# A hybrid mLSTM and pooling layer on eight cores: input projection weights as f32 pieces, and readout and state update in three PSUM banks

## The diff under test

`w_in` is laid out by the host as five pieces of 128x4096 f32 (q, k, v, o, u: 512 columns each) and a small `w_gate` (8 gate columns). SP loads piece p into a staging buffer (two buffers: one in the place of `Wout`, one in that of the residual rows), between and behind the first four `w_ada` blocks; ACT casts the first four row groups of it to bf16, DVE the other four, at given places of their lists, and PE's projections wait for both halves (`win_ready`). `Wout` and the first residual rows are loaded once the buffers are free. PE forms `zv` of both chunks ahead of `zo` for tile 0. The reciprocal of silu becomes Ln and Exp on ACT. In PSUM, heads 0 to 2 of the readout are in bank 4, those of the update in bank 5, and head 3 of both in bank 6; bank 7 joins the rotation, which is then over four. ACT's readout copy waits for the update too and is done in two steps (head 3, heads 0 to 2); DVE's state step of head 3 waits for the first of them.

```diff
+CSRC = [CQ, CK, CV, CO, CU_]
...
-        numv = psum[:, 4:6, :].rearrange("p b (h c) -> p (b h) c", h=2)
-        cuv = psum[:, 6:8, :].rearrange("p b (h c) -> p (b h) c", h=2)
+        headv = lambda b, h: psum[:, b, 129 * h:129 * h + 129] if h < 3 else psum[:, 6, 129 * (b - 4):129 * (b - 4) + 129]
+        order = [0, 1, 2, 7, 3, 4, 5, 6]
-        rot = {"n": 0, "of": 3}
+        rot = {"n": 0, "of": 4}
...
-                b = rot["n"] % rot["of"]
+                b = order[rot["n"] % rot["of"]]
...
-            if (b in (4, 6)) and fixed is not None:
-                held[b + 1] = evicts
+            if fixed in (4, 5):
+                before = tuple(before) + tuple(held.get(6, ()))
+                held[6] = evicts
...
+            def win_ready(p):
+                w.wait_ge(*at("wia", p)); w.wait_ge(*at("wid", p))
...
             def upd(c):
-                take("P_CU", c, evicts=(("Cst", c, 3),), fixed=6)
+                if c > 0:
+                    w.wait_ge(*at("Cst", c - 1, 3))
...
-            zv(0, 0); zo(0, 0); zv(0, 1); zo(0, 1); zu(0, 0); zu(0, 1)
+            zv(0, 0); zv(0, 1); zo(0, 0); zo(0, 1); zu(0, 0); zu(0, 1)
...
+            def win_cast(p):
+                w.wait_ge(*at(f"ldw{p % 2}", p))
+                c = CSRC[p]
+                e.activation(out=Win[:, 0:4, c:c + 512], in_=stage[p % 2][:, 0:4, :], func=AF.Copy).then_inc(*up("wia", p))
...
-                w.wait_ge(*at("P_NUM", c))
+                w.wait_ge(*at("P_CU", c))
...
-                e.activation(out=nsb[:, j, :, :], in_=numv[:, :, 0:129], func=AF.Copy).then_inc(*up("ns", c))
+                e.activation(out=nsb[:, j, 3, :], in_=headv(4, 3), func=AF.Copy).then_inc(*up("ns", c, 3))
+                e.activation(out=nsb[:, j, 0:3, :], in_=psum[:, 4, 0:387].rearrange("p (h c) -> p h c", h=3), func=AF.Copy).then_inc(*up("ns", c))
...
+            def win_cast(p):
+                w.wait_ge(*at(f"ldw{p % 2}", p))
+                c = CSRC[p]
+                e.tensor_copy(out=Win[:, 4:8, c:c + 512], in_=stage[p % 2][:, 4:8, :]).then_inc(*up("wid", p))
...
                 for h in range(4):
+                    if h == 3:
+                        w.wait_ge(*at("ns", c, 3))
...
-            mod(2); modx(2); mod(3); modx(3); mod(0); modx(0); mod(1); modx(1)
+            win_cast(0); mod(2); modx(2); mod(3); modx(3); mod(0); modx(0); mod(1); modx(1)
...
-            e.dma_start(out=Win[:, :, 0:1024], in_=w_in[:, :, 0:1024]).then_inc(*up("c_win0", by=16))
-            e.dma_start(out=Win[:, :, 1024:2048], in_=w_in[:, :, 1024:2048]).then_inc(*up("c_win1", by=16))
-            e.dma_start(out=Win[:, :, 2048:ZCOLS], in_=w_in[:, :, 2048:ZCOLS]).then_inc(*up("c_win2", by=16))
...
+            w.wait_ge(*at("wia", 4)); w.wait_ge(*at("wid", 4))
             e.dma_start(out=Wout, in_=w_out[:, :, :]).then_inc(*up("c_wout", by=16))
...
+            def win(p):
+                if p >= 2:
+                    w.wait_ge(*at("wia", p - 2)); w.wait_ge(*at("wid", p - 2))
+                elif p == 1:
+                    w.wait_ge(*at("P_silT"))
+                e.dma_start(out=stage[p % 2].rearrange("p k n -> p (k n)"), in_=w_in[p]).then_inc(*up(f"ldw{p % 2}", p, by=16))
...
             ada(1)
+            win(0)
...
             ada(2); ada(3)
+            win(1); win(2)
             xload(1)
+            win(3); win(4)
```

More of the change, by code:

```diff
@@ L25 @@
 CQ, CK, CV, CO, CIG, CFG, CU_ = 0, 512, 1024, 1536, 2048, 2052, 2056
+CSRC = [CQ, CK, CV, CO, CU_]
+WSRC = np.concatenate([np.arange(c, c + 512) for c in CSRC])
 MODS = [2, 3, 0, 1, 4, 5, 6, 7, 8, 9, 10, 11]
@@ L112, in build_nc @@
     gT_in = dt_in("gT_in", [128, 16]); g_post = dt_in("g_post", [2, D])
-    w_in = dt_in("w_in", [128, 8, ZCOLS]); w_out = dt_in("w_out", [128, 8, D])
+    w_in = dt_in("w_in", [5, 128, 8 * 512]); w_gate = dt_in("w_gate", [128, 64]); w_out = dt_in("w_out", [128, 8, D])
     w_up = dt_in("w_up", [8, 128, 8 * 512]); w_down = dt_in("w_down", [8, 128, 4 * 1024])
@@ L194, in build_nc @@
         assert o == AREA
+        stage = [fv(65536, 4096).rearrange("p (k n) -> p k n", k=8), fv(149568 + 16384, 4096).rearrange("p (k n) -> p k n", k=8)]
+        wgst = fv(49280, 64).rearrange("p (k n) -> p k n", k=8)
         Wup = hv(0, 32768).rearrange("p (b k n) -> p b k n", b=8, k=8)
@@ L377, in num @@
                 for h in range(4):
-                    e.matmul(numv[:, h, 0:129], lhsT=STb[j][:, h, :], rhs=vtok[i % 2][:, j, h, :], start=True, stop=False)
-                    ins = e.matmul(numv[:, h, 0:129], lhsT=qa[j][:, h, :], rhs=Cbf[:, h, :], start=False, stop=True)
+                    e.matmul(headv(4, h), lhsT=STb[j][:, h, :], rhs=vtok[i % 2][:, j, h, :], start=True, stop=False)
+                    ins = e.matmul(headv(4, h), lhsT=qa[j][:, h, :], rhs=Cbf[:, h, :], start=False, stop=True)
                 ins.then_inc(*up("P_NUM", c))
@@ L383, in upd @@
                 i, j = c // 2, c % 2
-                take("P_CU", c, evicts=(("Cst", c, 3),), fixed=6)
+                if c > 0:
+                    w.wait_ge(*at("Cst", c - 1, 3))
                 w.wait_ge(*at("kw", c)); w.wait_ge(*at("v", i, j))
                 for h in range(4):
-                    ins = e.matmul(cuv[:, h, 0:129], lhsT=kw[j][:, h, :], rhs=vtok[i % 2][:, j, h, :], start=True, stop=True)
+                    ins = e.matmul(headv(5, h), lhsT=kw[j][:, h, :], rhs=vtok[i % 2][:, j, h, :], start=True, stop=True)
                 ins.then_inc(*up("P_CU", c))
@@ L625, in pe @@
             rot["of"] = 8
+            held[5] = held[6] = (("ns", 15), ("Cst", 15, 3))
             for u in range(10, 16):
@@ L881, in act @@
             w.wait_ge(*at("c4"))
-            e.activation(out=sil, in_=call, func=AF.Exp, scale=-1.0).then_inc(*up("silexp"))
+            e.activation(out=sil, in_=call, func=AF.Exp, scale=-1.0).then_inc(*up("silexp", 0))
+            w.wait_ge(*at("silexp", 0)); w.wait_ge(*at("onec"))
+            e.activation(out=sil, in_=sil, func=AF.Ln, bias=onec[0:NM, :]).then_inc(*up("silexp", 1))
+            w.wait_ge(*at("silexp", 1))
+            e.activation(out=sil, in_=sil, func=AF.Exp, scale=-1.0).then_inc(*up("silexp", 2))
             pn(0)
+            win_cast(0)
             aff(0)
+            win_cast(1)
+            gates(0); qk("q", 0, 0); qk("q", 0, 1); decay(0); mu_store(0); qk("k", 0, 0); qk("k", 0, 1)
+            win_cast(2)
+            mu_load(0); enm(0)
             pn(1)
-            gates(0); qk("q", 0, 0); qk("q", 0, 1); decay(0); mu_store(0); qk("k", 0, 0); qk("k", 0, 1); mu_load(0); enm(0)
-            vv(0, 0); oo(0, 0); vv(0, 1); oo(0, 1); uu(0, 0); uu(0, 1)
+            vv(0, 0); vv(0, 1)
+            win_cast(3)
+            oo(0, 0); oo(0, 1)
+            win_cast(4)
+            uu(0, 0); uu(0, 1)
             aff(1)
@@ L1316, in dve @@
             pn(0)
-            mod(2); modx(2); mod(3); modx(3); mod(0); modx(0); mod(1); modx(1)
-            aff(0)
+            w.wait_ge(*at("gbl"))
+            e.tensor_scalar(out=gb[:, 1:2], in0=gb[:, 1:2], scalar1=-1.0, scalar2=None, op0=ALU.mult).then_inc(*up("gb1"))
+            w.wait_ge(*at("ldwg"))
+            e.tensor_copy(out=Win[:, :, CIG:CIG + 8], in_=wgst).then_inc(*up("wig"))
+            win_cast(0); mod(2); modx(2); mod(3); modx(3); mod(0); modx(0); mod(1); modx(1)
+            aff(0)
+            win_cast(1)
+            gates(0)
+            win_cast(2)
+            cols(0)
+            win_cast(3)
             pn(1)
-            gates(0); cols(0)
+            win_cast(4)
             aff(1)
@@ L1770 @@
     b_ada = f(b_ada)[0]
+    wi = part(f(w_in)[0], 8, ZCOLS)
     shared = {"w_ada": f(f(w_ada)[0].reshape(8, 128, 12, 512).transpose(2, 1, 0, 3)).reshape(12, 128, 4096), "b_ada": b_ada,
@@ L1774 @@
               "g_post": f(np.stack([f(g_post1)[0], f(g_post2)[0]])),
-              "w_in": part(f(w_in)[0], 8, ZCOLS), "w_out": part(f(w_out)[0], 8, D),
+              "w_in": wi[:, :, WSRC].reshape(128, 8, 5, 512).transpose(2, 0, 1, 3).reshape(5, 128, 4096).copy(), "w_gate": f(wi[:, :, CIG:CIG + 8]).reshape(128, 64), "w_out": part(f(w_out)[0], 8, D),
               "w_up": f(f(w_up)[0].reshape(8, 128, 8, 512).transpose(2, 1, 0, 3)).reshape(8, 128, 4096),
```

44 lines of the change are left out of this document (21 added, 23 removed).

## The program it belongs to

```python
mod = jnp.einsum('bd,de->be', jax.nn.silu(c), w_ada) + b_ada
sh1, sc1, ga1, sh2, sc2, ga2 = jnp.split(mod[:, None, :], 6, axis=-1)
hn = _rmsnorm(x, g_pre1) * (1.0 + sc1) + sh1
z = jnp.einsum('bld,de->ble', hn, w_in)          # q, k, v, o: 512 each; ig, fg: 4 each; u: 512
h, C1, n1, m1 = _mlstm_sequence(q, k, v, logf, ig, C0, n0, m0)
# per chunk: num = a*(q C0) + (s v); C1 = aL*C0 + sum_s wL k v^T; m is a running maximum
h = _rmsnorm(h, g_head) * jax.nn.sigmoid(o)
mix = jnp.einsum('blm,md->bld', concatenate([h, p_out]), w_out)
x = x + ga1 * _rmsnorm(mix, g_post1)
f = jnp.square(jax.nn.relu(hn2 @ w_up)) @ w_down   # hn2: normed x, modulated by sh2, sc2
x = x + ga2 * _rmsnorm(f, g_post2)
```

## Where the time went without the edit

| | |
|---|---|
| median of 3 runs | 1087.32 us (1086.9 to 1093.4) |
| profiled execution, its own time | 1090.27 us |
| its span (slowest core, core 2) | 1088.7 us |
| spans of the eight cores | 1063.8 to 1088.7 us |
| busy: PE, DVE, ACT, POOL | 890.5, 341.1, 358.9, 306.3 us |
| DMA | 137.51 MB, mean 126 GB/s |

### One profiled run, no edit

How to read it: one execution, slowest core, us unless ns; L and a number is a source line. 1 busy time by engine, 2 the same in 40 slices (tenths; PEclk the granted TensorE clock), 3 DMA queues, 4 the chain that set the end, 5 groups by cost and what they waited for, 6 DMA issues and landing times.

```text
span 1088.7 us, 16858 instructions; the slowest of 8 cores (1063.8 to 1088.7 us)
## 1 busy us (share of the span) xinstructions
PE 890.5 (82%) x5977; PEld 573.8 (53%) x6030; DVE 341.1 (31%) x650; ACT 358.9 (33%) x804; POOL 306.3 (28%) x310
## 2 busy tenths in 40 slices
PE   0426878998876758777866879999999999999997
PEld 0114634554543445454454537648576766667673
DVE  2210443434460463443443303122222213132211
ACT  1012443635352432343233412223333232333221
POOL 3000515444440625746616301102011111102020
PEclk9767877878997968797788989999999999999999
DMA  9997688998753625585487893020110203030200
GB/s 234 243 256 188 96 217 177 233 171 265 142 145 97 165 69 95 150 164 147 90 263 202 269 141 117 2 100 23 49 69 15 103 1 116 1 116 2 78 1 39
DMA packets 43938, 137.51 MB, mean 126 GB/s; under 512 B 5412, under 2 KB 23460, under 8 KB 38592
## 3 DMA queue, kind: packets, MB, share of 16 engines
q1 hardware_dynamic: 38080, 103.71, 30.9%
q0 software_dynamic: 4560, 24.27, 16.3%
q10 hardware_dynamic: 1216, 8.45, 2.6%
HBM read 139.01 MB, written 38.90 MB: 163 GB/s over the span
## 4 chain that ended last, share of the span: by engine, by line
PE 54%; DMA 16%; issue 8%; DVE 7%; POOL 6%; ACT 4%; another core or an unknown queue 2%; SPq 1%; DVEq 0%; ACTq 0%; POOLq 0%
PE psum L440 20%; PE psum L430 19%; DMA area<-muscr 5%; DMA muscr<-MA 4%; PE psum L410 3%; PE psum L315 2%; PE psum L307 2%; DMA area<-w_ada 2%; DMA area<-wb_dn 2%; POOL area L1440 2%; PE psum L324 2%; DMA gb<-b_fg 2%; ACT junk L647 1%; PE psum L536 1%
## 5 line engine op out<-in xcount | busy, mean ns | idle before, releaser
L430 PE MATMUL psum<-area 128*128 128x256 bf16 x2048 | 228.5, 274 | 5.6 <-DVE area L1121 4.9
L440 PE MATMUL psum<-area 128*128 128x512 bf16 x1000 | 225.4, 384 | 9.3 <-DMA area<-wb_dn 6.2
L430 PEld LDWEIGHTS psum<-area 128*128 128x128 bf16 x2048 | 201.2, 98 | 32.7 <-issue 6.9
L1471 POOL TENSOR_TENSOR area<-area 128x512 bf16<-128x512 f32 x64 | 67.6, 1058 | 410.8 <-ACT area L819 410.8
L440 PEld LDWEIGHTS psum<-area 128*128 128x128 bf16 x1024 | 100.8, 99 | 129.4 <-issue 14.9
L647 ACT ACTIVATE junk<-psum 128x512 bf16<-128x512 f32 (+1 forms) x68 | 40.6, 596 | 254.7 <-PE psum L440 176.6
L819 ACT ACTIVATE area<-psum 128x512 f32<-128x512 f32 x128 | 76.1, 597 | 132.0 <-PE psum L430 130.4
L307 PE MATMUL psum<-area 128*128 128x256 bf16 x768 | 100.7, 292 | 12.0 <-ACT area L781 8.7
L307 PEld LDWEIGHTS psum<-area 128*128 128x128 bf16 x768 | 78.1, 104 | 29.8 <-issue 16.6
L1147 DVE TENSOR_TENSOR area<-area 128x512 bf16<-128x512 f32 x64 | 46.0, 719 | 142.7 <-ACT area L819 142.7
L315 PE MATMUL psum<-area 128*128 128x512 bf16 x242 | 72.8, 454 | 7.8 <-ACT area L781 2.8
(11 more groups left out here) (231 smaller groups left out, 998.6 us busy)
## 6 DMA issues: line engine op xcount, KB each, us to landing
area<-w_ada SPq DMA_DIRECT2D x12, 2048.0 KB, 20.1
area<-x_p SPq DMA_DIRECT2D x32, 512.0 KB, 19.7
area<-x1scr SPq DMA_DIRECT2D x32, 512.0 KB, 5.4
area<-muscr ACTq DMA_DIRECT2D x8, 1024.0 KB, 8.4
wb_up<-w_up POOLq DMA_DIRECT2D x8, 1024.0 KB, 15.9
x1scr<-area SPq DMA_DIRECT2D x16, 512.0 KB, 11.3
wb_dn<-w_down POOLq DMA_DIRECT2D x8, 1024.0 KB, 11.4
area<-wb_up SPq DMA_DIRECT2D x8, 1024.0 KB, 12.1
```

Of the source, the lines that this page charges most:

```text
L430: ins = e.matmul(bk[:, mm * TT:(mm + 1) * TT], lhsT=Wup[:, mb, k, c0:c0 + 128], rhs=hn2T[t % 2][:, k, :], start=(k == 0), stop=(k == 7))
L440: ins = e.matmul(bk, lhsT=fT[:, m, r * 128:(r + 1) * 128], rhs=Wdn[:, m, half * 512:(half + 1) * 512], start=(n == 0), stop=(n == 31))
L1471: e.tensor_tensor(out=fT[:, 2 * u:2 * u + 2, :], in0=two(b), in1=two(b), op=ALU.mult).then_inc(*up("sqf_p", t, u))
```

## Measured

The edit saved 1.6% of the run time.

The changed kernel ran at a ratio of 0.9843 to the kernel before, 95% interval 0.9805 to 0.9881: 17 us faster (13 to 21), where 30 were forecast. Its profiled execution took 1072.4 us, with a span of 1070.8 on core 3. Against the 1090.3 of the profiled execution before that is 17.9 less. The MLP stage is as long as it was: PE is busy 442.9 of the last 450 us, and 442.7 of the last 451 before. So the difference lies in the start and the tile loop.

The account below looks back on a forecast made before the run. It took the start's wait for w_in, muscr round trips and full DMA engines as bounds before an unchanged MLP stage: 1090.3 - 20 - 10 - 5 - 1 + 2 + 4 = 1060.3, less 3.0 for the median: 1057 us, range 1042 to 1076.

Parts of the forecast that it names:

- The start: Start, up to tile 0's first W step: w_in as f32 pieces on SP brings it 20 us earlier, bounds 15 and 25.
- The four banks: Tile loop: zg no longer waits for ACT's hh copy; iterations 1-3 gain 10 us, 5 and 6 gain 5, 7 about 1.
- The split: Tile loop: ACT's readout copy in two steps with its added waits costs 2 us; uncovered, 9.4 at most.
- term (b): After the start: postponed w_ada blocks, x2, rows and w_out lengthen three muscr round trips, costing 4 us, bounds 0 and 12.
- what is late next is w_out: Iteration 1's output projection: w_out is the next late transfer, but lands 15 us before it is needed.
- banks that give nothing: Rival, tile loop: ACT runs hh and gates in the same order whenever zg is done; 1073 us, chance 0.13.
- the deferred transfers come back: Rival, after the start: DMA engines full throughout, each of three round trips grows 4 us; 1065 us, chance 0.14.

## Afterwards

### Why the prediction missed part of the gain

**The start** was forecast 20 us earlier and is 25.2 (W(0) 93.14 against 118.35), 0.2 past the bound of 25. Piece 0 landed at 28.8 (31), zg ran at 56.38 (56.4), MA was stored at 63.23 (64.6). The term was short because the store's hop was taken loaded, 12.4 us, and was 4.5 (63.23 to 67.69). The order of waits was not quite the forecast one either: POOL issued w_out behind the last cast, at 85.14, and its weights stood behind that, at 85.70. The figure of 25 from the Trainium skill (DMA: Bandwidth & Descriptors, Specifications) came out by luck, not for its reason: the DMA engines moved 295 GB/s from 25 to 50 us, not the Trainium skill's 358.

**The four banks** were forecast at 16, less 2 for the split, and alone with the split they gave 16: within 2 us. That the rotating bank and not the packing is the cause is shown by the kernel whose freed bank stays unused; it keeps all six waits behind hh, which the changed kernel has lost. Where the 16 fall was forecast less well: with the banks alone the muscr store of tile 4, the end of iteration 3, comes 17.1 us earlier (270.64 against 287.71), where 10 were forecast, and the end 17.9 by the two profiled executions, so that iterations 4 to 7 give one and not 6; x_s, 17.84 us there, takes part of it. So the sum of 16 came out in part by two errors that cancel.

**The split** was forecast at 2 and cost 1.7.

**The step that failed is term (b), the deferred transfers: 4 us with bounds 0 and 12, and "what is late next is w_out".** The lead fell from 26.7 us at the store of tile 1 to -3.0 at that of tile 2: about 30 us, and the pieces alone lost 22.5 in the same place and had nothing left at the end. So the term came to some 25 us, double its upper bound. The measured times, 1072.4 and 1075.0, still lie inside the stated 1042 to 1076. That is luck: the slow end was drawn for banks that give nothing, and the transfers filled it. Three things in the term were wrong.
- The list of what falls there left out the two w_fc casts of iteration 0, which start when the first weights do: 15 us of DMA time at q0's rate (2.1 MB at 141 GB/s). Moving all sixteen casts one iteration later gave 8 us back, more than any other move in this stretch; no run moves these two alone.
- The term priced the drain, not the order. All blocks queued together share the engines with q0, so the fifth w_ada block landed 48.50 us after it was issued and the sixth 72.0. In the kernel before the two took 52.2 and 51.3 us, but SP came to them at 54.98 and PE to the fifth at 129.26; now these places are 70.11 and 101.8, where PE's wait of 16.95 us begins. W_out, which was named as the next late one, landed 33.6 us after its issue, at 118.7, and PE's first output projection at 168.48 did not wait for it; moving it gave nothing. The adaLN blocks were needed first, by a step in PE's list that DVE's, ACT's and mu_load's lists stand behind.
- Their price was put on the muscr round trips. Their transfers did not grow: the load of tile 1 took 15.8 us (16.87 before), the stores of tiles 2 and 3 11.48 and 13.01 (12.52 and 13.54). Tile 1's trip grew by 9 us all the same, because its load was issued 22.75 us after the store, behind the late block on ACT. The wait moved to other transfers: w_ada, x of tile 2, gscr (19.47 us), x_s (18.22 after 8.70).

Under this lies what the prediction itself wrote, that the DMA work is not less. In the first 130 us the engines were at a mean of 0.89 before and 0.94 after. So the start could only shift work into the 15 us of DMA time that were idle from 100 to 120 us; that this is the bound on its worth is argued from the rows, no run shows it by itself. From 130 to 160 us the engines of the changed kernel have room again (0.75, then 0.42), so the rest of the loss is one of order: x of tile 2 and gscr, each behind the one before it. No run takes that part alone, and how much of the 25 us it holds stays open. The rival "the deferred transfers come back" had the transfers and the full engines right, but priced them as longer muscr trips, 12 us in all.

The Trainium skill (DMA: Bandwidth & Descriptors, Queues, rings and completion order) says that each engine serves its queues in turn, a packet at a time. In 70 to 119 us a packet of q0 held an engine for 2.0 us (0.526 x 49 x 16 / 206) and one of q1 for 0.57 (0.447 x 49 x 16 / 620); by that rule q0's heavier packets would take 78% of the time while both queues wait, an estimate. In 90 to 130 us q0 had 73.0% and q1 25.3%. The packet counts there, 229 and 598, are not equal, so the rows agree with the direction and do not show the turn itself.

### What to carry to other kernels

- Where the DMA engines are full, an earlier start can come to nothing, as the 25 us here did; list every transfer up to the next three deadlines, the ones that were always there too, and ask for each which engine's list stands behind it.
- A transfer's cost in a full stretch is its place in the order: 64 KB took 27 us behind others and 3.5 us in front of them. Moving loads that nobody needs yet, and small loads that somebody does, gave here 19 us without the pieces and 31 with them.
- A rotation of buffers one larger is priced by the waits that name the old reader; here the total came within 2 us, but not the iterations in which it falls, and with the moves the bank was worth 27 us and not 16.

### What was not expected of the hardware

- The adaLN matmuls of the start run at half clock in the changed kernel: granted clock 0.50 from 25 to 50 us, the lower of the two levels, after PE had been busy 4.64 of the first 25 us. Sixteen matmuls of L282 take 3.64 us there and 1.92 at the higher level; the last three rounds start 6.4 us apart. In 110 to 120 us, behind the wait for w_ada, the clock is again at 0.50 after 1.80 us of PE work in ten.
- Casting loads cost the DMA engines more than their written bytes say: q0 moved 3.64 MB in 25.8 us (141 GB/s written) beside q1's 6.80 MB in 21.9 us (310 GB/s). They read f32 and write bf16, so by bytes read q0's rate is 282 GB/s, near q1's.
